# Router of a two-layer trunk: tokens turned ahead of the norm, root and shift in token layout, logits begun in the projection, first expert block by a 0/1 matrix product

## Chip, core and metric

One core of one Trainium2 chip runs the whole program in one launch. The metric is the device time of that launch in microseconds (us), the median of several runs. TensorE (PE) multiplies, VectorE (DVE), ScalarE (ACT) and GpSimd (POOL) do the rest, SyncE (SP) issues most transfers. ScalarE and GpSimd also issue transfers, in their own program order.

## What is computed

A trunk of two layers over T = 640 tokens (512 of an image grid, 128 of context) of width D = 1024. Each layer mixes tokens (convolution, attention, a gated delta rule), projects the result and adds it to x; then a modulated norm and a mixture of 16 experts follow. The change is about this second half:

```
modulated_norm(x, g, shift, scale) = rmsnorm(x, g) * (1 + scale) + shift
pg = softmax(x @ wg + bg)                    # 4 groups; the best one, g_sel
le = (x @ we + be)[group g_sel]              # its 4 experts; the best two, i_top
w_top = softmax(le)[i_top] / sum * pg[g_sel]
hid = silu(x @ w1[e]) * (x @ w3[e])
y = sum over the two experts of w_top * (hid @ w2[e])
xc = xc + gate * y
```

Here x is the normed token; scale, shift and gate come from a modulation product (six parts of D per layer, made in chunks of 512 columns). All is float32.

## The kernel before

x is kept transposed in SBUF (xT: 128 features by 8 tiles k by 640 tokens). Each engine has its own program, and semaphores order them: `need(signal, n)` is a wait of that engine, and what stands behind it in the program waits too.

The output projection (L1168 to L1190, matmuls L1177 and L1178) runs over m = 0..7 output tiles, each with 8 inner products of 512 and 128 columns in two PSUM slots; VectorE adds each to x (L2199, L2201) and ScalarE squares it into hT (L1422). Behind the loop TensorE forms the raw logits as eight products with a 32-column weight (L1198, L1199; four of them side by side in the array), then the sum of squares over features (L1202, L1203). ScalarE turns it into the reciprocal root, a row of 640 in all partitions (L1425, L1426); VectorE multiplies the logits by it (L2233) and x by it for k = 0..3 (L1847), GpSimd for k = 4..7 (L2493); ScalarE applies scale and shift (L1440, L1441). TensorE brings the logits into token layout (L1209), and VectorE chooses group and experts (L2257 to L2280, which sets sel_ready).

Then come the slots. TensorE counts ranks (L1217 to L1220); VectorE computes each token's row in a list sorted by expert and padded to blocks of 128 rows (L2293 to L2308), and a 0/1 matrix hot_row with hot_blk (to L2316), from which TensorE makes the token number of each row of the first four blocks (L1236, copied to idx at L2325). Meanwhile TensorE turns the normed tokens into token layout (L1231, 40 turns), ScalarE copies them to htok (L1735), and SP stores them to DRAM (hx, L705). When all five chunks are stored, GpSimd gathers the rows of blocks 0 and 1 from hx (L2500), scatters all tokens to their two rows of xs (L2510, ten transfers) and gathers blocks 2 and 3. TensorE turns a gathered block into feature layout (L1243) and ScalarE copies it (L1743).

The experts run as pairs of blocks. One pair is, on TensorE: up(0), up(1) (L1259, 16 products each), turn_hidden (L1265), turn_block for the next pair (L1243), down (L1274). ScalarE applies SiLU (L1752), VectorE multiplies (L2344). SP loads the weights of both blocks of a pair: the first block's expert is always 0, loaded early; the second block's is read from `blocks` (blocks_ready) and loaded at L672; those of the next pairs only when all scattered rows have landed (xs_written, L717).

In layer 0 three chunks of the modulation product (13, 14, 15) are left for this place: `mod_rows` (L788) multiplies, ScalarE copies, `mod_turn` (L794) turns. Chunk 13 is multiplied behind the logits, chunks 14 and 15 behind the index product. SP loads chunk 15 only when chunk 13 has been used (L697, L684). On ScalarE, the copies of blocks 0 and 1 are followed in layer 0 by the 17 parameter loads of the next layer (`issue(load_params(l + 1))`, L1385), and these by the loop over pairs.

## Time and profile before

| what | value |
|---|---|
| median of 3 runs | 1743.92 us (1742.61 to 1746.83) |
| span of the profiled execution, first to last instruction | 1734.3 us |
| TensorE busy | 1519.5 us (88%) |
| VectorE, ScalarE, GpSimd busy | 748.1, 452.7, 249.3 us |
| mean granted TensorE clock, of full | 0.923 |

The span leaves out what lies around the first and the last instruction. Busy shares are means over the whole span; the two stretches that the change touches lie at about 530 to 700 us (layer 0) and 1363 to 1530 us (layer 1). In the rows below, a timeline row is: start, duration, engine, line, operation, output and inputs, shape, number of instructions merged in the row, and in brackets the idle time before it and what ended it. ACTq and SPq rows are transfers being issued. A float32 product of TensorE shows as two instructions (two passes). PEclk is the granted clock: 0.50 is 1.2 GHz, 1.00 is 2.4 GHz.

### The profile page before, as it was taken

The page shows a single profiled execution, that of the slowest core. Times are in us where ns is not written, and L with a number is a line of the kernel's source. Part 1 is how long each engine was busy: PE and PEld are TensorE (multiplying, and loading weights), DVE is VectorE, ACT ScalarE, POOL GpSimd, SP SyncE. Part 2 cuts the span into 40 slices and gives each one's busy share as a digit, 9 for nine tenths or more (in the row PEclk, how much of TensorE's full clock was granted, in tenths as well). Part 3 has the DMA queues.
Part 4 walks back from the last instruction along what each step waited for, and adds up shares of the span by engine and source line. Part 5 has one row for each costly group of instructions (what it writes and reads, how often), then busy time and mean ns, then how long its engine had stood idle before and what let it go on. Part 6 is the DMA issues. An engine that isn't in the chain of part 4 may idle for free. (4 is left out here: it accounts for less than half of the span.)

```text
span 1734.3 us, 22640 instructions
## 1 busy us (share of the span) xinstructions
PE 1519.5 (88%) x8517; PEld 955.1 (55%) x8517; DVE 748.1 (43%) x1564; ACT 452.7 (26%) x887; POOL 249.3 (14%) x450
## 2 busy tenths in 40 slices
PE   6899999968979969999589999997888894899993
PEld 3555565548875544545355556655777553445443
DVE  2279633646752240111345984265576325011116
ACT  2211323352312131222141122334331203122212
POOL 0211200034520040000220000002453002200002
PEclk9899999968999969999799999996899997899996
DMA  9369975842321269999441205283313303999965
GB/s 335 124 189 293 253 221 184 298 93 36 55 98 61 97 229 375 362 371 360 185 168 49 97 25 158 80 317 86 53 27 76 112 0 156 374 394 365 369 243 193
DMA packets 112942, 327.82 MB, mean 189 GB/s; under 512 B 15205, under 2 KB 27815, under 8 KB 98007
## 3 DMA queue, kind: packets, MB, share of 16 engines
q1 hardware_dynamic: 79056, 250.23, 42.1%
q0 software_dynamic: 14080, 53.48, 9.6%
q10 hardware_dynamic: 19718, 22.92, 3.9%
q8 instruction: 59, 0.97, 0.2%
q14 instruction: 29, 0.23, 0.0%
HBM read 254.51 MB, written 68.13 MB: 186 GB/s over the span
## 5 line engine op out<-in xcount | busy, mean ns | idle before, releaser
L835 PE MATMUL ps<-hreg,ring 128*128 128x512 f32 x768 | 398.0, 600 | 5.6 <-ACT hreg L1441 5.6
L836 PEld LDWEIGHTS ps<-hreg,ring 128*128 128x128 f32 x768 | 147.1, 192 | 185.9 <-issue 185.9
L1259 PE MATMUL ps<-ring,tok 128*128 128x512 f32 x544 | 238.4, 596 | 0.3 <-issue 0.2
L1259 PEld LDWEIGHTS ps<-ring,tok 128*128 128x128 f32 x544 | 104.0, 192 | 131.3 <-issue 131.3
L836 PE MATMUL ps<-hreg,ring 128*128 128x128 f32 x768 | 148.3, 275 | 0.0
L1274 PE MATMUL ps<-ring,work 128*128 128x512 f32 x272 | 122.3, 592 | 0.0
L2344 DVE TENSOR_TENSOR work<-work,ps 128x256 f32<-128x256 f32 x34 | 14.3, 422 | 249.7 <-ACT work L1752 249.7
L835 PEld LDWEIGHTS ps<-hreg,ring 128*128 128x128 f32 x768 | 117.6, 193 | 7.5 <-issue 7.4
L1900 DVE SCALAR_TENSOR_TENSOR mixA<-cin_reg,small,mixA 128x655 f32<-128x655 f32 x120 | 107.1, 895 | 0.0
L2348 DVE COPY zs<-ps 128x1024 f32<-128x1024 f32 x34 | 41.6, 1224 | 120.8 <-PE ps L1274 120.8
L1914 DVE SCALAR_TENSOR_TENSOR tmp_reg<-mixb_reg,small,tmp_reg 128x642 f32<-128x642 f32 x96 | 84.7, 882 | 0.0
L1274 PEld LDWEIGHTS ps<-ring,work 128*128 128x128 f32 x272 | 49.1, 191 | 48.8 <-issue 48.8
L2520 POOL DMA_INDIRECT hreg<-ys,slots x10 | 10.3, 1029 | 405.3 <-ACTq L1780 402.9
L2456 POOL COPY dsm<-cst 128x128 f32<-128x128 f32 x10 | 3.1, 312 | 454.5 <-DMA ring<-diag_own 454.5
L1177 PE MATMUL ps<-dnT,ring 128*128 128x512 f32 x128 | 65.5, 594 | 0.0
L1243 PE MATMUL ps<-cst,tok 128*128 128x128 f32 x304 | 43.9, 291 | 23.1 <-DMA tok<-hx,idx 23.0
L1479 ACT ACTIVATE mixb_reg<-ps 128x512 f32<-128x512 f32 x24 | 14.3, 598 | 174.0 <-PE ps L836 174.0
L2199 DVE SCALAR_TENSOR_TENSOR xT<-ps,small,xT 128x512 f32<-128x512 f32 x16 | 12.0, 751 | 102.5 <-PE ps L1178 102.5
L1752 ACT ACTIVATE work<-ps 128x256 f32<-128x256 f32 x34 | 12.9, 383 | 156.4 <-PE ps L1259 156.4
L788 PE MATMUL ps<-ring,small 128*32 128x512 f32 x368 | 49.9, 668 | 3.5 <-DMA ring<-in_w_mod 2.5
L1243 PEld LDWEIGHTS ps<-cst,tok 128*128 128x128 f32 x304 | 39.7, 197 | 24.0 <-issue 13.3
L1743 ACT ACTIVATE tok<-ps 128x1024 f32<-128x1024 f32 x38 | 38.9, 1023 | 48.4 <-PE ps L1243 48.4
(367 smaller groups left out, 2474.3 us busy)
## 6 DMA issues: line engine op xcount, KB each, us to landing
ring<-in_w SPq DMA_DIRECT2D x102, 1024.0 KB, 9.0
ring<-in_w_mod SPq DMA_DIRECT2D x23, 2048.0 KB, 10.2
ring<-in_w_in SPq DMA_DIRECT2D x12, 2048.0 KB, 14.9
ys<-zs ACTq DMA_DIRECT2D x34, 512.0 KB, 7.8
tok<-xs SPq DMA_DIRECT2D x30, 512.0 KB, 11.3
xs<-zero POOLq DMA_DIRECT2D x8, 1792.0 KB, 19.7
ys<-zero POOLq DMA_DIRECT2D x8, 1664.0 KB, 18.3
ring<-diag_own SPq DMA_DIRECT2D x80, 128.0 KB, 5.2
```

What stands on the lines that cost most here:

```text
L788: ins = mm(bank(bnk)[32 * j:32 * j + 32], condT[:, k, :], w[:, k, :], start=k < 4, stop=k >= 4)
L835: mm(o[:, 0:TS], lhs(k), rhs(k)[:, 0:TS], start=k == 0, stop=k == nk - 1)
L836: ins = mm(o[:, TS:T], lhs(k), rhs(k)[:, TS:T], start=k == 0, stop=k == nk - 1)
L1177: mm(gslot(gg % 2)[:, 0:TS], lhs, mix(k)[0], start=k == 0, stop=k == KD - 1)
L1243: ins = turn(ps[:, a + P * k:a + P * (k + 1)], xg[q].rearrange("p (m k) -> p k m", k=KD)[:, k], ident)
L1259: ins = mm(bank(2 + q), xgT[q][:, k, :], w, start=k == 0, stop=k == KD - 1)
L1274: ins = mm(bank(4 + 2 * q + n), hidT[:, P * f:P * (f + 1)], ring[2][:, 2048 * q + D * f + 512 * n:2048 * q + D * f + 512 * n + 512], start ...
L1479: A_(stage[t % 2][:, DPAD:DPAD + TS], gslot(g % 2)[:, 0:TS], ACT.Copy)
L1743: A_(xgT[q], ps[:, a:a + D].rearrange("p (k n) -> p k n", k=KD), ACT.Copy).then_inc(xg_copied.sem, 1)
L1900: last[t] = count(V.scalar_tensor_tensor(mixA[:, t, :], src, w, mixA[:, t, :], ALU.mult, ALU.add))
L1914: ins = V.scalar_tensor_tensor(out, src, w, out, ALU.mult, ALU.add)
L2348: V.tensor_copy(ysb[q], ps[:, 2048 + 1024 * q:3072 + 1024 * q]).then_inc(y_out.sem, 1)
```

## The change

Logits: six of the eight raw products move into the projection, four ahead of m = 5 and two ahead of m = 7. Norm: ScalarE, during the projection, squares each tile of x into one of three buffers and writes hT = x * scale, without root and shift. TensorE sums squares into one column per token chunk (token layout), ScalarE makes the root of five columns, and VectorE multiplies the turned logits by it. Tokens: the 40 turns of hT stand ahead of the ranks; ScalarE copies them to htok, and VectorE multiplies by the root and adds the shift there (`shift_tokens`, two chunks behind its choice, three behind hot_blk). The shift is brought into rows by two stores to DRAM and two broadcast loads on SP's queue. First block: VectorE builds a 0/1 tile of 128 rows per chunk (hot_first), and TensorE makes the transposed block 0 as a product of htok with it, in place of gather and turn. Block 1 is gathered as before, but turned within the first pair, which is written out ahead of TensorE's loop. In layer 0 the three modulation chunks all follow the ranks. blocks_ready follows the 0/1 tiles.

```diff
+        squares = [rst, tmp_reg[:, 0:T], tmp_reg[:, T:2 * T]]
+        r_col = st[:, 0:NCH]
+        shift_row = [zs[:, :, :].rearrange("p a b -> p (a b)")[:, D * i:D * (i + 1)] for i in range(2)]
...
+        hot_first = tflat[:, 4096:4096 + T].rearrange("p (c m) -> p c m", c=NCH)
...
+                need(mod2_ready, 1)
+                for i in range(2):
+                    dst = bass.AP(tensor=shift_rows, offset=(l * 2 + i) * D, ap=[[1, P], [P, KD], [1, 1]])
+                    sp.dma_start(dst, mod[:, 24:24 + KD, i:i + 1], allow_slow_non_contiguous=True).then_inc(shift_moved.sem, 16)
+                need(shift_moved, 32)
+                need(mixc_ready, 4)
+                for i in range(2):
+                    src = bass.AP(tensor=shift_rows, offset=(l * 2 + i) * D, ap=[[0, P], [1, D]])
+                    sp.dma_start(shift_row[i], src).then_inc(shift_moved.sem, 16)
...
+                def raw_logits(k):
+                    need(mod2_ready, 2)
+                    need(gemm_out[k % 2], (G_OUT + k) // 2 + 1)
+                    j = slice(32 * (k % 4), 32 * (k % 4) + 32)
+                    mm(ps[j, 3072:3072 + TS], wrA[:, 0, k, :], xT[:, k, 0:TS], start=k < 4, stop=k >= 4)
+                    ins = mm(ps[j, 3072 + TS:3072 + T], wrA[:, 1, k, :], xT[:, k, TS:T], start=k < 4, stop=k >= 4)
+                    if k == KD - 1:
+                        ins.then_inc(logit_rows.sem, 1)
+
                 for m in range(KD):
                     gg = G_OUT + m
+                    if m == 5:
+                        for k in range(4):
+                            raw_logits(k)
+                    if m == KD - 1:
+                        for k in range(4, 6):
+                            raw_logits(k)
...
-                need(mod2_ready, 2)
-                for k in range(KD):
...
-                ins.then_inc(logit_rows.sem, 1)
-                need(sq_sum, 1)
-                mm(bank(4), ones, hT[:, 0, 0:TS], start=True, stop=True)
-                mm(bank(5, TC), ones, hT[:, 0, TS:T], start=True, stop=True).then_inc(norm_ss.sem, 1)
+                for k in range(6, KD):
+                    raw_logits(k)
+                need(sq_added, KD - 2)
+                mm(ps[:, 2048:2048 + NCH], zero[:, :], cst[:, C_ONE:C_ONE + NCH], start=True, stop=False)
+                for t in range(NCH):
+                    mm(ps[:, 2048 + t:2049 + t], rst[:, tokens(t)], cst[:, C_ONE:C_ONE + 1], start=False, stop=False)
+                need(sq_ready, 2 * KD)
+                for t in range(NCH):
+                    ins = mm(ps[:, 2048 + t:2049 + t], squares[1][:, tokens(t)], cst[:, C_ONE:C_ONE + 1], start=False, stop=t == NCH - 1)
+                ins.then_inc(norm_ss.sem, 1)
...
-                    o = ps[:, 2048 + 20 * t:2068 + 20 * t]
...
-                if l == 0:
-                    mod_rows(13, 7)
-                    mod_turn(13, later_rows[1], 3200)
+                need(gemm_out[0], G_MOE // 2)
+                need(gemm_out[1], G_MOE // 2)
+                for c_ in range(NCH):
+                    if c_ >= 2:
+                        need(ht_raw, c_ - 1)
+                    for k in range(KD):
+                        if c_ == 0:
+                            need(h_ready, KD + k + 1)
+                        o = 1024 * (c_ % 2) + P * k
+                        ins = turn(ps[:, o:o + P], hT[:, k, c_ * P:(c_ + 1) * P], ident)
+                    ins.then_inc(ht_turned.sem, 1)
...
-                need(h_ready, 2 * KD)
...
+                if l == 0:
+                    mod_rows(13, 4)
+                    need(ht_raw, NCH)
+                    mod_rows(14, 2)
+                    mod_turn(13, later_rows[1], 3200)
+                    mod_rows(15, 3)
+                    mod_turn(14, later_rows[0], 3208)
+                    mod_turn(15, later_rows[1], 3216)
...
                     up(0)
+                    if first:
+                        need(xf_loaded[1], 16)
+                        turn_block(1, 2048)
                     up(1)
-                    need(xf_loaded[0], 32)
+                    need(xf_loaded[0], 16)
...
-                need(ht_copied, NCH)
-                need(slots_ready, 1)
-                if l == 0:
-                    mod_rows(14, 2)
...
-                need(xf_loaded[0], 16)
-                turn_block(0)
-                need(xf_loaded[1], 16)
-                turn_block(1, 2048)
+                need(ht_raw, NCH)
+                for b in range(2):
+                    mm(bank(b), zero[:, :], hreg[:, 0:512], start=True, stop=False)
+                for c_ in range(NCH):
+                    need(sel_ready, 3 + c_)
+                    need(ht_copied, c_ + 1)
+                    for k in range(KD):
+                        ins = mm(ps[:, P * k:P * (k + 1)], htok[:, c_, :].rearrange("p (m k) -> p k m", k=KD)[:, k], hot_first[:, c_],
+                                 start=False, stop=c_ == NCH - 1 and k % 4 == 3)
+                ins.then_inc(xg_turned.sem, 1)
+                pair(0, first=True)
...
-                with pe.Fori(0, NPAIR) as pr:
+                with pe.Fori(1, NPAIR) as pr:
...
+                def scaled_tokens():
+
+                    need(mod2_ready, 1)
+                    for k in range(KD):
+                        need(gemm_out[k % 2], (G_OUT + k) // 2 + 1)
+                        if k >= 3:
+                            need(sq_added, k - 2)
+                        A_(squares[0 if k == 0 else 1 + (k + 1) % 2], xT[:, k, :], ACT.Square).then_inc(sq_ready.sem, 1)
+                        A_(hT[:, k, 0:TS], xT[:, k, 0:TS], ACT.Copy, scale=A[1][:, k, 0:1])
+                        A_(hT[:, k, TS:T], xT[:, k, TS:T], ACT.Copy, scale=A[1][:, k, 1:2]).then_inc(h_ready.sem, 1)
+                        if k == KD - 1:
+                            need(norm_ss, 2)
+                            step(A_(r_col, ps[:, 2048:2048 + NCH], ACT.Ln, scale=1.0 / D, bias=eps_c))
+                            A_(r_col, r_col, ACT.Exp, scale=-0.5).then_inc(norm_r.sem, 1)
...
-                norm(1)
+                scaled_tokens()
+                def copy_turned(c_):
+                    need(ht_turned, c_ + 1)
+                    A_(htok[:, c_, :], ps[:, 1024 * (c_ % 2):1024 * (c_ % 2) + D], ACT.Copy).then_inc(ht_raw.sem, 1)
+
+                for c_ in range(NCH):
+                    copy_turned(c_)
...
-                    for n, bnk in ((14, 2), (15, 3)):
+                    for n, bnk in ((13, 4), (14, 2), (15, 3)):
...
-                    ins = V.tensor_tensor(hT[:, 0, :], hT[:, 0, :], hT[:, k, :], ALU.add)
...
+                    if k >= 2:
+                        need(sq_added, k - 1)
+                    V.tensor_tensor(rst, rst, squares[1 + (k + 1) % 2], ALU.add).then_inc(sq_added.sem, 1)
...
-                add_square(KD - 1)
-                need(norm_r, 2)
                 need(logit_rows, 3)
-                V.tensor_tensor(lrow, ps[:, 3072:3072 + T], rst, ALU.mult).then_inc(logit_copied.sem, 1)
-                for k in range(4):
-                    norm_one(k)
+                V.tensor_copy(lrow, ps[:, 3072:3072 + T]).then_inc(logit_copied.sem, 1)
...
-                step(V.tensor_tensor(lr, ps[:, 2048:2148].rearrange("p (c n) -> p c n", c=NCH), crb, ALU.add))
+                need(norm_r, 2)
+                step(V.tensor_tensor(lr, ps[:, 2720:2820].rearrange("p (c n) -> p c n", c=NCH), wide(r_col, 20), ALU.mult))
+                step(V.tensor_tensor(lr, lr, crb, ALU.add))
...
+                def shift_tokens(c_):
+                    need(ht_raw, c_ + 1)
+                    need(shift_moved, 64)
+                    V.scalar_tensor_tensor(htok[:, c_, :], htok[:, c_, :], r_col[:, c_:c_ + 1], shift_row[c_ // 4], ALU.mult, ALU.add)\
+                        .then_inc(ht_copied.sem, 1)
+
+                for c_ in range(2):
+                    shift_tokens(c_)
...
+                for c_ in range(2, NCH):
+                    shift_tokens(c_)
+                need(ranks, 2)
+                V.tensor_copy(idx[:, :], ps[:, 3072:3076]).then_inc(slots_ready.sem, 1)
+                row_numbers = route_c[:, X_ROW:X_ROW + P]
+                for c_ in range(NCH):
+                    step(V.tensor_scalar(hot_first[:, c_], row_numbers, sl[:, c_:c_ + 1], None, ALU.is_equal))
+                    V.scalar_tensor_tensor(hot_first[:, c_], row_numbers, sl[:, NCH + c_:NCH + c_ + 1], hot_first[:, c_],
+                                           ALU.is_equal, ALU.add).then_inc(sel_ready.sem, 1)
...
-                need(ranks, 2)
-                V.tensor_copy(idx[:, :], ps[:, 3072:3076]).then_inc(slots_ready.sem, 1)
...
-                need(norm_r, 2)
-                for k in range(4, KD):
-                    G.tensor_tensor(hT[:, k, :], xT[:, k, :], rst, ALU.mult).then_inc(norm_xp.sem, 1)
...
-                first_rows_of(0)
                 first_rows_of(1)
+                first_rows_of(2)
...
-                settle(xg_turned, 1)
-                first_rows_of(2)
```

## Rows read from the trace of the kernel before

**Rows 1.** Windows, layer 1: us, PE PEld DVE ACT POOL busy, PEclk, DMA, GB/s.

```profile
1363.00:1426.00 63.00, 63.00 (x249) 35.41 (x249) 15.09 (x33) 7.48 (x10) 0.00 (x0) 1.00 0.01 2
...
1465.40:1478.60 13.20, 0.00 (x0) 0.00 (x0) 1.12 (x7) 0.00 (x0) 8.00 (x9) 0.52 0.93 341
```

**Rows 2.** Timeline, layer 1: start, us, engine, line, count, idle before.

```profile
1433.90 0.38 PE L1178 MATMUL ps<-dnT,ring 128*128 128x128 f32 x2
...
1434.22 1.09 PE L1198 MATMUL ps<-xT,work 128*32 128x512 f32 x8
...
1440.88 7.75 DVE L1847 TENSOR_TENSOR hreg<-xT,rst 128x640 f32<-128x640 f32 x4
...
1448.55 0.25 DVE L2257 TENSOR_TENSOR small<-ps,work 128x100 f32<-128x100 f32 x1
...
1453.54 0.24 DVE L2280 TENSOR_TENSOR small<-work 128x80 f32<-128x80 f32 x1
...
1460.74 2.05 PE L1231 MATMUL ps<-cst,hreg 128*128 128x128 f32 x16 [0.16 <-ACT dnT L1735]
...
1461.87 1.99 ACT L1735 ACTIVATE dnT<-ps 128x1024 f32<-128x1024 f32 x2 [0.22 <-PE ps L1231]
...
1462.71 0.20 DVE L2316 TENSOR_TENSOR work<-work 128x40 f32<-128x40 f32 x1
...
1462.97 2.40 PE L1236 MATMUL ps<-work 128*128 128x4 f32 x20 [0.18 <-DVE work L2316]
...
1468.16 1.01 POOL L2500 DMA_INDIRECT tok<-hx,idx  x1 [20.21 <-DMA hx<-dnT]
...
1478.64 4.03 PE L1243 MATMUL ps<-cst,tok 128*128 128x128 f32 x16 [13.27 <-DMA tok<-hx,idx]
...
1482.69 14.09 PE L1259 MATMUL ps<-ring,tok 128*128 128x512 f32 x32
...
1505.73 13.90 PE L1259 MATMUL ps<-ring,tok 128*128 128x512 f32 x32
...
1495.71 2.57 SPq L672 DMA_DIRECT2D ring<-in_w  x4
```

**Rows 3.** Timeline of layer 0, as in the group before.

```profile
600.66 0.38 PE L1178 MATMUL ps<-dnT,ring 128*128 128x128 f32 x2
...
632.07 5.34 PE L788 MATMUL ps<-ring,small 128*32 128x512 f32 x32
...
652.98 1.02 ACT L1743 ACTIVATE tok<-ps 128x1024 f32<-128x1024 f32 x1 [4.15 <-PE ps L1243]
...
665.05 3.68 ACTq L1385 DMA_DIRECT2D small<-in_router_we  x1
...
672.12 0.50 PE L1265 MATMUL ps<-cst,work 128*128 128x128 f32 x2 [3.12 <-DVE work L2344]
...
681.36 13.90 PE L1259 MATMUL ps<-ring,tok 128*128 128x512 f32 x32
```

**Rows 4.** Window of layer 1, TensorE: us, busy, clock, DMA, GB/s.

```profile
1483.00:1483.50 0.50, 0.50 (x2) 1.00 1.02 418
```

**Rows 5.** Timeline of TensorE in layer 1's solver: products of 128 columns.

```profile
1243.15 2.02 PE L1102 MATMUL ps<-ring 128*128 128x128 f32 x16 [0.27 <-ACT ring L1678]
```

**Rows 6.** Groups by line: busy us, mean ns, idle before.

```profile
L2369 DVE SCALAR_TENSOR_TENSOR hreg<-dnT,small,hreg 128x1024 f32<-128x1024 f32 x10 | 12.8, 1284 | 0.4
```

**Rows 7.** SP's waits in 1425 to 1520: us, times, longest.

```profile
SPq L717 <- DMA xs<-dnT,slots: 26.0, 1, 26.0
```

**Rows 8.** DMA issues in 1495 to 1499: count, KB, us to landing.

```profile
ring<-in_w SPq DMA_DIRECT2D x4, 1024.0 KB, 7.6
```

**Rows 9.** DMA issues in 595 to 690: count, KB, us to landing.

```profile
ring<-in_w_mod SPq DMA_DIRECT2D x1, 2048.0 KB, 7.8
```

**Rows 10.** One line's DMA issues: ns min/median/max, first, last start.

```profile
L1385 ACTq DMA_DIRECT2D tmp_reg<-in_conv_a_w x2: 272/681/1090, 2.1 to 655.6; - x2
```

**Rows 11.** Line L2510, the scatter's twenty DMAs.

```profile
DMA to landing us min/median/max: 10.8/13.2/16.5
```

More of the change, by code:

```diff
@@ L497, in build @@
         logits = signal("logits", 1)
[L498 to L502 removed]
+        rt_in = signal("rt_in", 2)
+        rt_exp = signal("rt_exp", 2)
+        sel_ready = signal("sel_ready", 2 + NCH)
         ranks = signal("ranks", 2)
@@ L510, in build @@
         xg_loaded = [signal(f"xg_loaded{i}", 16 * (NPAIR - 1), 16) for i in range(2)]
-        xf_loaded = [signal(f"xf_loaded{i}", 32) for i in range(2)]
+        xf_loaded = [signal(f"xf_loaded{i}", 16 + 16 * i) for i in range(2)]
         xg_turned = signal("xg_turned", NBLK + 2, 2)
@@ L1221, in _ @@
                 ins.then_inc(ranks.sem, 1)
-                need(h_ready, 2 * KD)
-                need(gemm_out[0], G_MOE // 2)
-                need(gemm_out[1], G_MOE // 2)
-                for c_ in range(NCH):
-                    if c_ >= 2:
-                        need(ht_copied, c_ - 1)
-                    for k in range(KD):
-                        o = 1024 * (c_ % 2) + P * k
-                        ins = turn(ps[:, o:o + P], hT[:, k, c_ * P:(c_ + 1) * P], ident)
-                    ins.then_inc(ht_turned.sem, 1)
+                if l == 0:
[6 more added lines that the diff above has]
+                    mod_turn(15, later_rows[1], 3216)
                 need(sel_ready, 2)
@@ L1244, in turn_block, with pair @@
                     ins.then_inc(xg_turned.sem, 1)
-                def pair(pr):
+                def pair(pr, first=False):
                     def at(n):
@@ L1416, in _, with first_norm @@
                     bias_copy(l)
-                def norm(n):
-                    for k in range(KD if n == 1 or l == 0 else 0):
-                        if n == 1:
-                            need(gemm_out[k % 2], (G_OUT + k) // 2 + 1)
+                def first_norm():
+                    for k in range(KD if l == 0 else 0):
                         A_(hT[:, k, :], xT[:, k, :], ACT.Square).then_inc(sq_ready.sem, 1)
-                    need(norm_ss, n + 1)
-                    lo = 0 if l == 0 and n == 0 else 2048
+                    need(norm_ss, 1)
+                    lo = 0 if l == 0 else 2048
```

59 lines of the change are left out of this document (16 added, 43 removed).

## The prediction

> **What bounds the kernel now.** I read the stage windows first. In the output projection TensorE is busy all 63 of 63 us at the full clock; behind it, ahead of the expert blocks, there is a stage in which it does nothing for 13 us at half clock while the DMA engines are busy [rows 1]. The timeline then gives the length of the whole hole. In layer 1 the projection ends at 1434.28 (1433.90 + 0.38) and the first expert product starts at 1482.69: 48.4 us. The reader should see three parts there: the router's choice (a chain ending with L2280 at 1453.78), the slot arithmetic (to L2316 at 1462.91), and the way of the tokens through DRAM (gather issued at 1468.16, block turned from 1478.64) [rows 2]. In layer 0 the hole runs from 601.04 (600.66 + 0.38) to the copy of block 1 at 652.98, 52 us, and the pair that follows stops once more: its hidden turn L1265 starts only at 672.12, because ScalarE first issues the next layer's 17 parameter loads, behind that copy and up to 668.73, some 15.7 us [rows 3]. What counts is the start of the second pair, from which TensorE runs without a gap: 71.5 us after the projection in layer 1 (1505.73), 80.3 in layer 0 (681.36). The change is worth what it moves these two points. All else in the 1734.3 us span I leave as it is; the span lies 9.6 us under the median of the runs, and I keep that distance. A difference under 0.3% (5.2 us) is about what a measurement can't tell from no change.
>
> **The change part by part** (times are us after the projection's new end, unless they are absolute).
>
> *Logits inside the projection.* Four of eight raw products go ahead of m=5, two ahead of m=7. One group costs 1.09 (L1198 [rows 2]) on an engine that has no gap there [rows 1]: 2 x 1.09 + 0.2 for the seams = +2.4 us on the path, in each layer. The last two follow the projection one after the other, since the last waits for its addition to x, and end at 2.3 (two groups and a seam).
>
> *Norm in token layout.* Removed: the 640-wide logarithm and root, the products of the raw logits and of x with it (the four VectorE products L1847 alone hold that engine 7.75 us ahead of L2257 [rows 2]), GpSimd's four, sixteen shifts on ScalarE, which fall beside these. Added on the path: 11 one-column products and 5 logit products, 32 passes; nearest row L1236, 20 passes in 2.40, 0.12 each = 3.8; with the semaphore steps they end at 6.5. Logarithm and root of five columns lie beside the logit products. The choice itself took 1448.55 to 1453.78, 5.2, plus one small instruction, 0.3: choice at 12.1 (before: 19.5, so 7.4 less, 5.0 after the 2.4).
>
> *Turns ahead of the choice.* 40 turns of raw tokens at 0.128 (L1231, 16 in 2.05 [rows 2]) to 0.25 (L1243, 16 in 4.03): 5.1 to 10.0 us from 6.5 on. I take 0.128 for most, ending at 12 to 13.5; ScalarE's copies of 1.0 keep up. VectorE now shifts two chunks behind its choice, 1.28 each [rows 6], until 14.7, while TensorE forms the ranks, for which VectorE had to wait before; the shifts fill that wait and no more. So hot_blk comes as far behind the choice as before, 9.1 (1453.78 to 1462.91 [rows 2]), at 21.2. Then three more shifts, 3.9: tokens ready at 25.1. From the last copy's end (1463.86) over the stores of hx to the gather's start it took 4.3 (1468.16) [rows 2]: 29.4, in absolute time 1466.1, 2.1 us earlier than before. The two stores and two loads of the shift rows stand on SP's queue ahead of the table load of route_c, with some 60 us of projection to land in; no row has four-byte elements, so I price them from 0 up to late by some us, and take 0. If that cover failed, every us would delay the shifted tokens by one.
>
> *First block by a product.* Removed: block 0's gather (10.5 us from 1468.16 to 1478.64). Added: two zeroing products of 512 columns (four passes of 0.43, the 32 of L1259 taking 13.90 [rows 2]: 1.7 us, 3.4 at half clock) and 40 products of 128 columns, 80 passes. Lower bound for a pass 0.117 (L1102, 16 in 2.02, the last lasting 0.27 [rows 5]), upper 0.25 (the turns at the low clock): 9.4 to 20. TensorE idles 6 us before this, so the index product L1236 starts at the low clock: 20 passes at up to 0.25, I take 4.6 instead of 2.40, to 25.8; zeroing 3.4, to 29.2; products mostly at full clock, 9.7; the copy 1.1: the first expert product at 40.0. In layer 1 that is 1476.7, 6.0 us earlier than before. VectorE's ten instructions for the 0/1 tile (128 columns; between 0.24 for 80, L2280, and 1.28 for 1024; I take 0.3 each with the step between) lie beside the zeroing and the products, which take 2 us a chunk against 0.6: nothing. Without that cover the products would wait up to 3 us. They do push blocks_ready to about 31, and with it the load of the second expert, which the pair needs at 49; so nothing either, while it lands within 16 us.
>
> *Block 1 inside the first pair.* Its gather starts at 29.4, and block 0's landed 10.5 us after its issue; it is needed at 40.0 + 7.0, so the first half of the pair hides it. But its turn (1.1) and ScalarE's copy (1.1) now stand between the two halves: the pair takes 25.3 instead of 23.0. Layer 1's second pair: 2.4 + 40.0 + 25.3 = 67.7, at 1502.0, 3.7 us earlier. It also needs weights: SP waits 26.0 us for all scattered rows and issues their loads at 1495.71 [rows 2, 7], which land 7.6 later [rows 8]. GpSimd starts 2.1 earlier, so 1495.7 - 2.1 + 7.6 = 1501.2. The two meet; **layer 1: -3.7**.
>
> *Layer 0.* The modulation products of chunk 13, once done while VectorE chose, now stand behind the ranks, and only then may SP load chunk 15 (ready at 16.6, 7.8 to land [rows 9], 24.5). Both used to be hidden. Chunk 15's rows (2.7 at least; 5.34 for two [rows 3], 3.5 at the low clock) and turns follow, to 31; index product, zeroing and products then end at 46.4; first expert product at 47.5, absolute 650.9, some 2 us earlier than before. Now the new wait: ScalarE copies block 1 only after the first half, 8.1 us into the pair, and the parameter loads stand behind that copy in its program, ahead of both SiLUs. From that copy to the hidden turn it was 19.1 (652.98 to 672.12): 27.2 after the pair's start, where TensorE is ready at 16.2. Eleven us of idling instead of three, with the clock lost: 0 to 2 us, I take 1. From the hidden turn to the next pair 9.2. Sum 2.4 + 47.5 + 27.2 + 1.0 + 9.2 = 87.3 against 80.3: **layer 0: +7.0**.
>
> Sum: 1743.9 - 3.7 + 7.0 = **1747.2 us**.
>
> **The rivals.**
> (1) *Faster: the parameter loads issue quickly.* The same loads took 0.27 us each at the kernel's start and 1.09 here [rows 10]. At 0.3 the 17 take 5 us, ScalarE needs 3.4 more (668.73 to 672.12), and the hidden turn starts at 16.5: layer 0 gets 2.4 + 47.5 + 16.5 + 9.2 = 75.6, -4.7, and the sum 1735.5. For it: the scatter is further on by then. Against it: the DMA engines are as full as before. The Trainium skill, DMA: Bandwidth & Descriptors, section Issuing engines are not separate DMA queues, holds that a sequencer's time for issuing is usually small beside the transfer, which would give this rival's time; the trace has 15.7 us of issuing [rows 3] and does not agree.
> (2) *Slower: the low clock during the turns.* TensorE does only narrow products between 2.3 and 6.5. If it falls to 1.2 GHz there and the 40 turns leave it so, they end at 16.5, and the ranks behind them, at half clock too, come 4.5 us after VectorE is ready for them: +4.5 in both layers, 1756.2. It decides as soon as the turns run at 0.25 throughout. Against it: 16 turns at the low clock (from 1478.64) were followed by full clock at 1483.0, when one product had begun [rows 2, 4]. The Trainium skill, TensorE: Matmul & The Clock Gate, section Part 4: PE-mode transpose, says that transposes don't engage the full clock, which would bring this rival about; that row speaks against it.
> (3) *Slower: the scattered rows land late in layer 1.* They took 10.8 to 16.5 us [rows 11]. With the long figure the second pair's weights come 5.7 later, at 1506.9, 4.9 after TensorE is ready: 1752.1. For it: the loads of the second expert now start after the scatter instead of before.
>
> **How the numbers follow.** The forecast 0.48, rival 1 0.17, rival 2 0.15, rival 3 0.15, others 0.05. The forecast's own range is 1743 to 1751 (2 us either way from the clock in the products, 2 from the landing of chunk 15, 1 from the end of the stall, not all at once). The range 1735 to 1757 reaches to all three rivals. Faster by over 0.3% (under 1738.7): most of rival 1 and a little of the rest, 0.18. Slower (over 1749.2): rivals 2 and 3 and the forecast's upper end, 0.37. Within: 0.45.
>
> **What would show it.** Right: layer 1's first expert product some 40 us behind the projection's end, with no DMA wait ahead of block 1's turn; in layer 0 TensorE idle about 11 us ahead of its first hidden turn, released by ScalarE after its queue of parameter loads, and a wait for the modulation load ahead of chunk 15's rows. Wrong: parameter loads of 0.3 us each (rival 1); turns at 0.25 throughout (rival 2); TensorE waiting for weights at the second pair of layer 1 (rival 3); or a wait for the shift rows, which I priced at nothing.

## The result, and the profile after

The changed kernel takes 1766.24 us (1760.08 to 1769.29, 4 runs) where the kernel before, run beside it, takes 1743.26: ratio 1.0122, 95% interval 1.0099 to 1.0145. It is **slower by 1.2%**, 23 us, and the forecast of 1747.2 with its range up to 1757 did not hold. The profiled execution has 1760.08 us and a span of 1758.3, 24.0 more than the span shown before. In all four runs the time lies 1.8 us above the span; so most of the 9.6 us that the prediction kept between span and median was no fixed surround, but a profiled execution quicker than the median run, as the one shown here is too.

First, where the 24.0 us lie. What stands ahead of the router is untouched, and yet it differs between executions: over the runs below whose projection is the same as the changed kernel's, the first projection ends anywhere from 602.9 to 614.8 us. So all positions here are counted from the end of the projection, as in the prediction. The table gives the start of the first and of the second pair behind it (first pair: the first expert product of it).

| us behind the projection's end | layer 0: first pair | layer 0: second pair | layer 1: first pair | layer 1: second pair |
|---|---|---|---|---|
| before | 52.2 | 80.3 | 48.4 | 71.4 |
| after, measured | 56.6 | 92.1 | 48.5 | 73.8 |
| after, predicted | 47.5 | 84.9 | 40.0 | 65.3 |

The two second pairs come 11.8 and 2.4 us later than before, and the projections are 2.45 us longer each (below): 19.1 of the 24.0. The other 4.9 lie in stretches that the change leaves alone, and such stretches move by as much between executions.

The timeline of TensorE in layer 1, which answers to [rows 2]: start, duration, engine, line, operation, output and inputs, shape, count, and in brackets the idle time before and what ended it.

```profile
1456.04 0.38 PE L1207 MATMUL ps<-dnT,ring 128*128 128x128 f32 x2
...
1461.26 1.27 PE L1237 MATMUL ps<-work 128*128 128x20 f32 x10
...
1467.98 1.09 PE L1249 MATMUL ps<-cst,hreg 128*128 128x128 f32 x8 [0.19 <-ACT dnT L1770]
1468.90 0.35 PE L1253 MATMUL ps<-small,cst 128*128 128x80 f32 x2
...
1476.76 4.43 PE L1270 MATMUL ps<-work 128*128 128x4 f32 x20 [6.44 <-DVE work L2363]
1481.05 3.76 PE L1332 MATMUL ps<-hreg,zero 128*128 128x512 f32 x4
1484.60 19.17 PE L1337 MATMUL ps<-tok,dnT 128*128 128x128 f32 x80
1504.97 7.11 PE L1293 MATMUL ps<-ring,tok 128*128 128x512 f32 x16 [1.21 <-ACT tok L1785]
...
1530.23 2.31 PE L1293 MATMUL ps<-ring,tok 128*128 128x512 f32 x5
```

The projection ends at 1456.42; logits (L1237), turns (L1249), ranks (L1253), index product (L1270) and zeroing (L1332) come within about 1 us of where they were expected. Then stands the row that was not: the 80 passes of block 0's product (L1337) take 19.17 us, 0.24 each, where 9.7 had been taken. The clock is not the cause. The windows (length, busy time and count of each engine, granted clock, DMA share, GB/s) of the projection, as in [rows 1], and of the product in either layer:

```profile
1386.00:1449.00 63.00, 63.00 (x263) 34.93 (x262) 13.90 (x29) 11.40 (x21) 0.00 (x0) 1.00 0.06 18
1484.60:1503.70 19.10, 19.10 (x81) 18.98 (x79) 2.46 (x11) 0.00 (x0) 11.04 (x12) 0.94 0.90 340
642.60:661.60 19.00, 19.00 (x81) 18.88 (x79) 2.78 (x12) 0.00 (x0) 9.76 (x11) 0.97 0.99 380
```

The clock is at 0.94 and 0.97 of full, and the weight loads (second engine, PEld) fill the time as much as the products do: 18.98 of 19.10 us. In the projection they fill 35 of 63. The view of one line gives the duration of its loads in ns, minimum, median and maximum. For the product:

```profile
L1337 PEld LDWEIGHTS ps<-tok,dnT x160: 334/336/338, 641.7 to 1503.2; 128*128 128x128 f32 x160
```

And for the expert products:

```profile
L1293 PEld LDWEIGHTS ps<-ring,tok x544: 186/190/191, 662.9 to 1703.1; 128*128 128x128 f32 x182
```

The same 128x128 load takes 336 ns here and 190 there. What differs to the eye is the access: `htok[:, c_, :].rearrange("p (m k) -> p k m", k=KD)[:, k]` takes every eighth element of a row. The timeline of layer 0, which answers to [rows 3]:

```profile
605.93 0.39 PE L1207 MATMUL ps<-dnT,ring 128*128 128x128 f32 x2
...
630.77 3.22 PE L802 MATMUL ps<-ring,small 128*32 128x512 f32 x16 [6.01 <-DMA ring<-in_w_mod]
...
642.53 19.14 PE L1337 MATMUL ps<-tok,dnT 128*128 128x128 f32 x80
...
662.88 7.11 PE L1293 MATMUL ps<-ring,tok 128*128 128x512 f32 x16 [1.21 <-ACT tok L1785]
...
677.01 2.20 ACTq L1421 DMA_DIRECT2D small<-in_w_in  x1
...
679.24 4.58 ACTq L1421 DMA_DIRECT2D small<-in_router_we  x1
...
687.22 0.70 PE L1299 MATMUL ps<-cst,work 128*128 128x128 f32 x2 [8.03 <-DVE work L2398]
...
689.42 4.62 PE L1308 MATMUL ps<-ring,work 128*128 128x512 f32 x8
...
698.43 1.88 PE L1293 MATMUL ps<-ring,tok 128*128 128x512 f32 x4
```

Here the reader sees the two new waits that were forecast, 6.0 us for modulation chunk 15 and 8.0 us ahead of the first hidden turn, behind ScalarE's parameter loads (from 670.92 up to 683.82), with the slow product between them.

### The profile page after: what moved, and what is told of

Read it like the earlier page. It is cut to its first block and busy times, and to the rows that moved or that the text cites. A ratio compares the mean times of both kernels' runs of the same rounds, so it can differ in the third digit from the quotient of the medians.

```text
span 1758.3 us, 23054 instructions
## 1 busy us (share of the span) xinstructions
PE 1565.7 (89%) x8705; PEld 997.5 (57%) x8705; DVE 749.3 (43%) x1586; ACT 446.9 (25%) x887; POOL 232.2 (13%) x440
## 3 DMA queue, kind: packets, MB, share of 16 engines
q8 instruction: 62, 1.02, 0.3%
## 5 line engine op out<-in xcount | busy, mean ns | idle before, releaser
L2510 POOL COPY dsm<-cst 128x128 f32<-128x128 f32 x10 | 3.1, 308 | 459.0 <-DMA ring<-diag_own 459.0
L1794 ACT ACTIVATE work<-ps 128x256 f32<-128x256 f32 x34 | 12.9, 383 | 151.2 <-PE ps L1293 151.2
L2518 POOL TENSOR_TENSOR dsm<-dsm 128x120 f32<-128x120 f32 (+4 forms) x150 | 48.2, 321 | 11.8
L1380 PE MATMUL ps<-cst,hreg 128*128 128x128 f32 x80 | 16.3, 372 | 36.0 <-DVE hreg L2423 36.0
```

Source lines behind the costliest of these rows:

```text
L2518: ins = G.tensor_tensor(rest, rest, prod, ALU.subtract)
```

## The experiments

Each is an edit of the changed kernel unless it says otherwise. Ratios are to the kernel before, with their 95% interval; the changed kernel itself stands at 1.0122.

**Weights side by side.** ScalarE's copy reorders the token row, so that tile k lies in one piece; the turns of a gathered block and VectorE's shifts follow the new order (their lines are left out here):

```diff
-A_(htok[:, c_, :], ps[:, a:a + D], ACT.Copy)
+A_(htok[:, c_, :].rearrange("p (k m) -> p k m", k=KD), ps[:, a:a + D].rearrange("p (m k) -> p k m", k=KD), ACT.Copy)
...
-ins = mm(ps[:, P * k:P * (k + 1)], htok[:, c_, :].rearrange("p (m k) -> p k m", k=KD)[:, k], hot_first[:, c_],
+ins = mm(ps[:, P * k:P * (k + 1)], htok[:, c_, P * k:P * (k + 1)], hot_first[:, c_],
```

> The changed kernel, but ScalarE's copy writes the token rows tile by tile, so that the 128 weight columns of each product of block 0 lie side by side instead of eight elements apart (the block turns read them side by side too; the result is the same). Theory, the distance between the weights sets the pass: a weight load of 336 ns becomes one of about 192 (the other products' loads), a pass 0.126 instead of 0.24 (L1102: 16 in 2.02), the 80 passes 10.1 us instead of 19.1. Layer 0 gains 9.0. In layer 1 the first expert product comes 9.0 earlier, but the second pair then meets its weights, which SP asks for only at 1512.2, when the scattered rows have landed: gain 8 to 9. Sum 1766 - 17.5 = 1748.5. Rival, the passes are slow from the DMA traffic on the same rows or from adding to PSUM regions in turn: 19.1 us as now, 1766.

Measured: 1751.47 us, ratio 1.0042 (1.0017 to 1.0067), some 14 us less than the changed kernel. The view of the product's line in this kernel:

```profile
L1337 PEld LDWEIGHTS ps<-tok,dnT x160: 192/192/337, 638.1 to 1481.2; 128*128 128x128 f32 x160
```

The timeline of its TensorE in layer 1, then a window of the product in layer 0:

```profile
1472.05 9.54 PE L1337 MATMUL ps<-tok,dnT 128*128 128x128 f32 x80
```
```profile
639.00:648.50 9.50, 9.50 (x81) 9.43 (x79) 2.81 (x12) 0.00 (x0) 7.06 (x9) 0.94 0.94 317
```

A load takes 192 ns, a pass 0.119, the product 9.54 us instead of 19.17, and layer 0's first pair starts 9.6 us earlier (47.0). The window shows the DMA engines nearly as full as they were, 0.94 against 0.99, so their traffic was not the cause; nor was PSUM, which is written as before. The waits of TensorE in layer 1 (total, times, longest) have one new row:

```profile
PE ps L1293 <- DMA ring<-in_w: 4.8, 1, 4.8
```

The second pair waits 4.8 us for weights, as expected: SP asks for them only when the scattered rows have landed. The gain in layer 1 was smaller than expected all the same (second pair at 71.9 instead of 73.8). Part is the clock, which fell during the logit products there (L1237 took 2.30 instead of 1.27), and part a new cost for VectorE: its shifts now read the shift row eight elements apart. Two of them in the timeline of the changed kernel:

```profile
617.92 2.47 DVE L2323 SCALAR_TENSOR_TENSOR dnT<-dnT,small,zs 128x1024 f32<-128x1024 f32 x2
```

And two in this one, where a single shift takes 2.09 us in the median instead of 1.28:

```profile
1453.88 4.08 DVE L2325 SCALAR_TENSOR_TENSOR dnT<-dnT,small,zs 128x1024 f32<-128x1024 f32 x2
```

**How far apart.** One kernel with another distance in each token chunk:

```diff
+if c_ == 0: ins = mm(o, htok[:, c_, P * k:P * k + P], hot, ...)                                   # side by side
+if c_ == 1: ins = mm(o, htok[:, c_, 256 * (k // 2):...].rearrange("p (m s) -> p s m", s=2)[:, k % 2], hot, ...)
+if c_ == 2: ins = mm(o, htok[:, c_, 512 * (k // 4):...].rearrange("p (m s) -> p s m", s=4)[:, k % 4], hot, ...)
+if c_ == 3: ins = mm(o, htok[:, c_, :].rearrange("p (m s) -> p s m", s=8)[:, k], hot, ...)
+if c_ == 4: ins = mm(o, hot, htok[:, c_, :].rearrange("p (m s) -> p s m", s=8)[:, k], ...)        # exchanged
```

> The changed kernel with another distance between the weights in each of the five token chunks of block 0's product: side by side, 2, 4 and 8 elements apart, and in the fifth chunk the operands are exchanged (the 0/1 tile as weights, the tokens 8 elements apart as the moving side). Block 0 then holds its features in another order, so only the durations of these products in layer 0 are read. Theory, the distance of the weights: 0.13 us a pass for the first chunk, 0.24 for the fourth, the second and third between them, and 0.13 for the fifth. Rival, DMA traffic or PSUM: all five alike at 0.24. A third, the distance on either side costs: the fifth slow as well.

Measured, in the groups of layer 0 (busy us of 16 passes, mean ns of one, idle before). Lines L1340 to L1348 are the five chunks in order:

```profile
L1346 PE MATMUL ps<-tok,dnT 128*128 128x128 f32 x16 | 4.0, 402 | 0.0
L1344 PE MATMUL ps<-tok,dnT 128*128 128x128 f32 x16 | 3.9, 397 | 0.0
L1348 PE MATMUL ps<-dnT,tok 128*128 128x128 f32 x16 | 3.9, 411 | 0.0
...
L1340 PE MATMUL ps<-tok,dnT 128*128 128x128 f32 x16 | 2.6, 327 | 0.0
L1342 PE MATMUL ps<-tok,dnT 128*128 128x128 f32 x16 | 2.0, 281 | 0.0
```

The loads of three of these lines, from the views of the lines:

```profile
L1342 PEld LDWEIGHTS ps<-tok,dnT x32: 196/196/197, 647.3 to 1491.5; 128*128 128x128 f32 x32
...
L1344 PEld LDWEIGHTS ps<-tok,dnT x32: 311/329/329, 649.2 to 1495.1; 128*128 128x128 f32 x32
...
L1348 PEld LDWEIGHTS ps<-dnT,tok x32: 189/209/209, 656.7 to 1502.5; 128*128 128x128 f32 x32
```

Two elements apart cost nothing (0.125 a pass, load 196 ns); four cost as much as eight (0.24; 329 ns). The first chunk's 2.6 us were run in part at half clock (granted clock 0.50 from 644 to 646 us). The fifth chunk decides between the theories: its loads are quick (209 ns), and its passes take 0.24 all the same, at the full clock. So the third one holds, the distance costs on either side. On the side of the weights the cost comes between two and four elements; the moving side was tried at eight alone. The Trainium skill, SBUF — State Buffer, section Door 1: The DMA port swizzle, explains such a step: reads run at full rate while at least two in succession fall into the same line of 16 bytes, and each new line costs. Two float32 elements apart there are two reads to a line, four apart one, so the step measured is where that rule puts it; the Trainium skill's figure there, that four float32 elements may be stepped free, is not what was measured (329 ns against 192).

**Block 0 gathered again.** The product, its zeroing and its 0/1 tiles undone; the rest of the change kept.

```diff
-for b in range(2): mm(bank(b), zero[:, :], hreg[:, 0:512], start=True, stop=False)
-for c_ in range(NCH): ...  mm(..., hot_first[:, c_], ...)
+need(xf_loaded[0], 16)
+turn_block(0)
...
-first_rows_of(1); first_rows_of(2)
+first_rows_of(0); first_rows_of(1)
```

> The changed kernel with its product for block 0 undone: block 0 is gathered and turned as in the kernel before (the 0/1 tiles of 128 rows and the zeroing are gone too), block 1 still turned inside the pair. Theory, the product is the costlier way: the first gather starts where it does now (640.3 in layer 0, 1484.0 in layer 1), lands 10.5 later, is turned in 4.0 and copied in 1.1, so the first expert product comes 7 us earlier in layer 0 and 5 in layer 1: 1766 - 12 = 1754. Rival, the lost time lies ahead of the product (narrow products, turns, shifts), and gather and product cost the same: 1763 to 1769.

Measured: ratio 1.0030 (1.0007 to 1.0052), 16 us less than the changed kernel. The first pairs start at 41.7 and 40.5, the second at 81.8 and 68.4. As a way to block 0 the product with its weights eight apart was worse than the gather that it replaced. That the product with its weights side by side is better than the gather is not shown: their intervals, 1.0017 to 1.0067 (which pays for slower shifts as well) and 1.0007 to 1.0052, overlap. The first pair of layer 0 takes 40.1 us, though, not 35.5: its first half runs in part at the low clock behind the wait for the rows (granted clock 0.50 from 656.5 to 662 us; 9.8 us instead of 6.9 to the turn of block 1), and the wait ahead of its hidden turn has grown from 8.0 to 9.8.

**The parameter loads earlier.**

```diff
+act.wait_ge(mod_turned, ROUTER_MODS[-1] + 1)
+issue(load_params(l + 1))
 copy_tokens(0, 0)
 copy_tokens(0, 1, 2048)
-act.wait_ge(mod_turned, ROUTER_MODS[-1] + 1)
-issue(load_params(l + 1))
```

> The changed kernel, but ScalarE issues the next layer's 17 parameter loads in layer 0 ahead of the copy of block 0, while TensorE is at block 0's product, instead of behind the copy of block 1. Theory, the 8.0 us for which the hidden turn of layer 0 waits, and the low clock behind it, come from these loads standing ahead of the SiLUs: the first pair of layer 0 takes 25.3 us as in layer 1 instead of 35.6, 1766 - 10.3 = 1756. Rival, the first pair waits for something else that takes the loads' place (the scattered rows, the weights of the second pair), or the loads in their new place hold up the copy of block 0: under 3 us, 1763 to 1766.

Measured: ratio 1.0026 (1.0008 to 1.0045). In the profiled execution the first pair of layer 0 takes 25.3 us, exactly layer 1's; its timeline shows no wait ahead of the hidden turn (L1299):

```profile
651.81 2.45 ACTq L1421 DMA_DIRECT2D small<-in_router_we  x1
...
689.66 0.39 PE L1299 MATMUL ps<-cst,work 128*128 128x128 f32 x2
```

All 17 were issued in 8.8 us (645.49 to 654.26), most of it beside the index product and the zeroing. In total the runs gained more, some 16 us, than the 10.3 that the pair shows. The profiled execution can't explain the rest: it took 1761.00 us where the median is 1751.60, and its first pair starts 2.9 us later than the changed kernel's (59.5), as TensorE ran at the low clock ahead of the product (granted clock 0.50 from 638.4 to 653 us). It may lie in the loads, whose time in their old place varies much: 12.9 us to issue in the changed kernel's execution, 18.4 in that of the logits behind the projection (below), where the hidden turn waits 13.5 instead of 8.0. That is argued, not shown.

**Chunk 13 behind the logits again.**

```diff
 ins.then_inc(logits.sem, 1)
+if l == 0: mod_rows(13, 6)
...
-mod_rows(13, 4)          # behind the ranks
```

> The changed kernel, but in layer 0 chunk 13 of the modulation product stands behind the logits again, ahead of the turns. Theory, its place behind the ranks delays the load of chunk 15 (issued 15.9 us after the projection's end, TensorE then waits 6.0 for it): issued at 8, it lands before chunk 14 is done, and the index product of layer 0 starts some 7 us earlier, at 22 instead of 29.4 behind the projection. About 7 us less than the changed kernel in all. Rival, the turns and ranks that now stand behind chunk 13 come 1.8 us later and push the slots, or the load lands late anyway among the stores of hx: 0 to 3 us.

Measured: 1763.66 us, ratio 1.0088 (1.0064 to 1.0113). The index product starts at 22.7 instead of 29.4 and the wait for chunk 15 is gone, as expected; but the second pair comes only 4.0 earlier (88.1). The first pair grew from 35.5 to 37.7, since its first half ran in part at the low clock (8.80 us instead of 7.11), and the wait behind the parameter loads is still there (8.2). In the total the gain is not clear: the interval overlaps that of the changed kernel (1.0099 to 1.0145).

**Raw logits behind the projection.**

```diff
-if m == 5: ... raw_logits(k) for k in range(4)
-if m == KD - 1: ... raw_logits(k) for k in range(4, 6)
...
-for k in range(6, KD): raw_logits(k)
+for k in range(KD): raw_logits(k)
```

> The changed kernel with one part undone: all eight raw logit products stand behind the projection again, four side by side. Theory, the last two products inside and behind the loop end no earlier than all eight behind it, since they wait for the last tile's addition to x: the projection is 2.4 us shorter in each layer and nothing behind it comes later, 4.8 us less in all. Rival, the logits now end later by the two groups: the choice moves by 1.2 to 2.4 us and the gain is 0 to 2.

Measured: 1761.77 us, ratio 1.0088 (1.0061 to 1.0116), 4.5 to 6 us less. That is the size that the theory had, but this interval too overlaps the changed kernel's. In the changed kernel the two groups take 1.24 and 1.21 us of the projection, and the last two products end 2.4 us behind it; with all eight behind it, side by side, they end 2.4 behind it too. In layer 1 nothing behind comes later (second pair at 73.9). In layer 0 of the profiled execution it does: the first pair at 58.1 instead of 56.6, the second at 99.7 instead of 92.1, most of it the parameter loads, 18.4 us to issue instead of 12.9.

**The scatter ahead of the gathers**, on top of weights side by side.

```diff
+for c_ in range(NCH): settle(ht_copied, c_ + 1); ...  # ten scatters
 need(slots_ready, 2)
 settle(hx_stored, 16 * NCH)
 first_rows_of(1); first_rows_of(2)
-for c_ in range(NCH): settle(ht_copied, c_ + 1); ...
```

> The kernel with plain weights (e1_plain_weights), and GpSimd scatters all tokens before it gathers blocks 1 and 2, instead of behind these gathers and behind the wait for hx. Theory, layer 1's second pair there waits 4.8 us for weights that SP asks for only when all scattered rows have landed: the scatter starts some 10 us earlier and takes this wait away, 4.8 us less than e1_plain_weights in layer 1, nothing in layer 0. Rival, block 1's gather, now behind ten scatters, lands too late for its turn inside the first pair, and the wait only moves there.

Measured: ratio 1.0009 (0.9987 to 1.0032). Layer 1's wait for weights is gone, but the rival holds: block 1's rows now come late, its turn waits, and the half pair behind it runs in part at the low clock (8.67 instead of 7.11). Layer 1's second pair starts at 73.5, no earlier than with the wait (71.9). The timeline of TensorE there:

```profile
1496.45 1.97 PE L1277 MATMUL ps<-cst,tok 128*128 128x128 f32 x8 [3.84 <-DMA tok<-hx,idx]
```

**Six edits together**: the five above (not the gather, not the distances) and the zeroing products ahead of the index product.

> Six edits of the changed kernel together: plain weights, parameter loads ahead of the copy of block 0, chunk 13 behind the logits, raw logits behind the projection, scatter ahead of the gathers, and the two zeroing products ahead of the index product, where TensorE waits. Theory, the costs add: layer 0's second pair comes 28 us earlier (9 product, 7 chunk 15, 10.3 parameter loads, the rest zeroing) and layer 1's 12.8 (9 and 3.8), both projections are 2.4 shorter: 1766 - 45.6 = 1720.6, some 25 us less than the kernel before. Rival, covers fail as the path gets shorter (the parameter loads hold up the copy of block 0, the second expert's weights land late): 1725 to 1735.

Measured: 1741.13 us, ratio 0.9978 (0.9956 to 1.0001). Some 20 us short of the theory; the rival's first cover failed, and by far more than it said. The path is now so short that the parameter loads are issued while GpSimd scatters, and the last one alone takes 18.02 us. Block 0's product ends at 640.3, and ScalarE copies it at 653.70, in the timeline:

```profile
635.64 18.02 ACTq L1415 DMA_DIRECT2D small<-in_router_we  x1
...
653.70 1.02 ACT L1780 ACTIVATE tok<-ps 128x1024 f32<-128x1024 f32 x1 [31.89 <-issue]
```

That is layer 0 alone. Layer 1, which has no such loads, fell short as well: its second pair starts at 71.4 where the theory gives 61.0. The first pair is at 41.2, and behind it TensorE waits 3.2 us for block 1's rows and runs the next half at a lower clock (8.59 instead of 7.11), as with the scatter ahead of the gathers.

**Two repairs.** Shift rows stored in tile order (sixteen small stores instead of two), so that VectorE reads them side by side; parameter loads on GpSimd's queue.

```diff
+for b in range(KD):
+    dst = bass.AP(tensor=shift_rows, offset=(l * 2 + i) * D + P * b, ap=[[1, P // KD], [P // KD, KD], [1, 1]])
+    sp.dma_start(dst, mod[b:P:KD, 24:24 + KD, i:i + 1], ...).then_inc(shift_moved.sem, 16)
...
 first_rows_of(3)
+for dst, src in load_params(l + 1): G.dma_start(dst, src).then_inc(prm_later, 16)
```

> The changed kernel with its two largest new costs repaired: weights side by side as in e1_plain_weights, but with the shift rows stored in that order too, so that VectorE reads them side by side; and the parameter loads on GpSimd's queue, behind its last gather, instead of ScalarE's. Theory, the product gains 9.0 in each layer, layer 0's first pair takes 25.3 instead of 35.5, and 4.8 are given back in layer 1, where the second pair waits for weights: 1766 - 23.5 = 1742.5, level with the kernel before. Rival, GpSimd's loads are late for layer 1 or hold up other transfers: 1750 or more.

Measured: 1742.20 us, ratio 0.9973 (0.9950 to 0.9995), the total that the theory had, by another split. Layer 1's second pair starts at 65.0, what the prediction had given it (65.3). Layer 0's first pair takes 30.6: its hidden turn waits no longer, but the second pair waits 5.2 us for weights. The wait that had been expected in layer 1 came in layer 0, whose first pair also starts at 50.0, 2.4 later than a gain of 9.0 would have it, as the stretch ahead of the product ran at the low clock.

**The second set**: both repairs, chunk 13, logits and zeroing, and the scatter in two parts around the gather of block 1.

> The two repairs of e12_two_repairs, and chunk 13 behind the logits, the raw logits behind the projection, zeroing ahead of the index product, and GpSimd's scatter in two parts (chunks 0 and 1 ahead of the wait for hx, then the gather of block 1, then the rest and the gather of block 2). Theory, the first expert product comes 38 us behind the projection in both layers and the pair takes 25.3, so the second pair starts at 63, where it was 80.3 and 71.4 in the kernel before: 25 us less than the kernel before, 1720. Rival, block 1's rows or the second expert's weights land too late for the shorter path: 1725 to 1735.

Measured: **1720.62 us** (1718.59 to 1728.71), ratio 0.9865 (0.9837 to 0.9893), 1.35% faster than the kernel before. First pairs at 38.1 and 38.7, second at 67.9 and 63.9. Layer 1 is where the theory put it. Layer 0 comes 4.0 later, since TensorE waits there 2.4 us for the rows of block 2 and runs the next products in part at the low clock (L1307 4.83 us instead of 3.60). Its timeline:

```profile
644.12 7.11 PE L1292 MATMUL ps<-ring,tok 128*128 128x512 f32 x16 [1.21 <-ACT tok L1782]
...
663.05 1.59 PE L1276 MATMUL ps<-cst,tok 128*128 128x128 f32 x8 [2.42 <-DMA tok<-hx,idx]
```

**The kernel before with the parameter loads on GpSimd**, to see what of that gain isn't the change's.

> The kernel before, with nothing of the change, but the parameter loads on GpSimd's queue behind its last gather. Theory, these loads cost it the 5.2 us by which its first pair of layer 0 (28.2) is longer than that of layer 1 (23.0): 5 us less than the kernel before. Rival, the pair waits for its rows or weights anyway: no difference.

Measured: 1743.52 us, ratio 0.9984 (0.9963 to 1.0005). Its second pair of layer 0 comes at 75.5 instead of 80.3, as expected; in the total that is at the edge of what can be told. So the move of these loads by itself explains a small part of the second set's gain; how the rest divides between the product, the scatter's order and the smaller edits was not tried one by one, and neither was this set with a gather in the product's place.

## Why the prediction missed

*The failed step* is one term of the sum, the pass of block 0's product. The prediction gave it bounds, 0.117 (L1102, [rows 5]) to 0.25 (the turns at the low clock), 9.4 to 20 us for all, and took 9.7, "products mostly at full clock". Measured: 19.14 and 19.17. The upper bound held the value, but under the wrong heading: the prediction let the clock alone decide between the ends, and the clock was indeed nearly full. What decided was the distance between the elements, which the weights side by side showed (9.54 us, 0.119 a pass, within 2% of the lower bound). The row taken as the nearest, L1102, reads its operands side by side. The rows of before that read tokens eight apart are the turns of a gathered block (L1243), and in time distance is free for a turn: at full clock eight of them take 1.05 us in the changed kernel (L1277), and 1.04 where the rows lie side by side. But the trace of before had a sign. The weight loads of these turns, and of the turns L1231, whose weights lie side by side:

```profile
L1243 PEld LDWEIGHTS ps<-cst,tok x304: 185/193/230, 645.8 to 1684.9; 128*128 128x128 f32 x152
...
L1231 PEld LDWEIGHTS ps<-cst,hreg x80: 137/142/370, 623.0 to 1462.4; 128*128 128x128 f32 x80
```

193 ns in the median against 142; with the rows side by side the first falls to 141 (L1277 with weights side by side). The distance lengthens a turn's load but not the turn; with a product it lengthens both. No row that was read from the trace of before is a product with such operands, and the right conclusion would have been to keep the upper end in the range: with 20 instead of 9.7 in each layer, 1747.2 + 2 x 10.3 = 1767.8. The range had only 2 us either way for it. That the two products' excess, 2 x 9.45 = 18.9, equals the miss of 19.0 is partly luck: the other terms of the two stretches came out 3.2 us better, and 5 us were lost outside (below).

*Logits inside the projection*: +2.4 a layer forecast, 1.24 + 1.21 measured; with them undone the gain in the runs is of that size, though not clear of the noise.

*Norm, choice, turns, slots*: choice at 12.1 forecast, 11.7 measured (both layers); turns to end at 12 to 13.5, measured 12.6; hot_blk 21.2, measured 20.3; index product 4.6, measured 4.43, zeroing 3.4, measured 3.76. The shift rows were never waited for.

*Block 1 inside the pair*: 25.3 forecast, 25.3 measured in layer 1 (1504.97 to 1530.23), with no DMA wait ahead of its turn.

*Layer 0*: first expert product 47.5 forecast, 56.6 measured; the product alone is 9.4 of these 9.1, the rest came out a little better. The 46.4 in the forecast does not follow from its own terms, 31 + 4.6 + 3.4 + 9.7 = 48.7; it needs the index product at 2.4. Measured were 3.39 for it and 3.76 for the zeroing, behind modulation rows done at 29.4. The hidden turn was to come 27.2 behind the pair's start with 11 us of idling; it came at 24.3 with 8.0, since the loads took 12.9 us to issue instead of 15.7. The low clock behind it cost 2.0 instead of 1.0 (11.2 us to the next pair instead of 9.2). Sum 92.1 instead of 84.9: 7.2 of miss, 8.5 in layer 1. The remaining 5 us between the forecast and the profiled span lie outside both stretches.

*Rival 1* (quick parameter loads) fell in its size, not in its direction: 15 of the 17 took 0.27 to 0.55 us, but the last two 2.20 and 4.58. The price of 0.3 each came from one load. The dear one, the last of the 17, took 5.66 us at the kernel's start too (its 3.68 is that of [rows 3]), in the trace of before:

```profile
L1385 ACTq DMA_DIRECT2D small<-in_router_we x2: 3682/4670/5657, 11.7 to 665.1; - x2
```

In the six edits together all 17 took 30.6 us. The Trainium skill's rule cited for this rival (DMA: Bandwidth & Descriptors, section Issuing engines are not separate DMA queues) compares the issuing with the transfer itself; no row gives the landing of these loads, so neither these times nor the 15.7 us that the prediction held against it, a sum over 17 issues, decide it.

*Rival 2* (turns at the low clock) came for a while. Four windows of the changed kernel's layer 0, the first with the logit products, the others with the turns:

```profile
611.00:612.20 1.20, 1.20 (x13) 1.20 (x13) 0.00 (x0) 0.47 (x2) 0.00 (x0) 1.00 0.00 0
612.30:613.40 1.10, 1.10 (x11) 1.10 (x11) 0.83 (x4) 0.00 (x0) 0.00 (x0) 0.80 0.00 0
613.60:616.40 2.80, 2.80 (x15) 2.80 (x15) 2.39 (x14) 2.05 (x2) 0.00 (x0) 0.50 0.00 0
616.60:618.90 2.30, 2.06 (x20) 1.82 (x18) 2.13 (x8) 1.94 (x2) 0.00 (x0) 1.00 0.03 7
```

The clock fell to 0.50 as the turns began, and rose to 1.00 while TensorE did next to nothing but turns, so the rival's "throughout" did not come. The ranks started at 12.5, 0.8 behind the choice, and VectorE had its first two shifts to do until 14.1. The Trainium skill's rule cited for this rival (TensorE: Matmul & The Clock Gate, section Part 4: PE-mode transpose) is not borne out by that rise.

*Rival 3* (rows land late in layer 1) did not show, because the slow product gave them 9.5 us more. With the product repaired it came: 4.8 us in layer 1, or 5.2 in layer 0.

## What to carry to other kernels

Price a new product by a row whose operands lie in memory as the new ones do, element distance included; look at its weight loads too, not only at its passes; and where there is no such row, keep the dear end in the range instead of choosing by the clock. Reorder data once in the copy that already moves them (ScalarE's copy out of PSUM did it at no cost) and check who else reads them in the new order. When a path is shortened, look at what else is queued on the engines beside it: here gain after gain moved the wait to the parameter loads, the scattered rows or a gather, and even the last set still waits 2.4 us for block 2's rows in layer 0.

## What the runs showed of the hardware

- A product of TensorE with float32 weights four or eight elements apart takes 0.24 us a pass of 128 columns at full clock instead of 0.12, and so does one whose moving operand is eight apart; weights two apart are free (0.125). Turns don't pay in time (1.05 against 1.04 for eight), though their loads take 193 ns instead of 141.
- VectorE pays too: with one operand eight elements apart a shift of 1024 columns took 2.09 us instead of 1.28. ScalarE's copy out of PSUM took 1.02 us with its source eight apart and without.
- The time to issue a small transfer isn't a property of the transfer: the load of router_we took ScalarE 1.13 to 18.02 us, the most where GpSimd scattered beside it. That is not all of it, as at the kernel's start, with no scatter beside it, it took 5.66 us in the kernel before and 6.46 in the changed one. On GpSimd's queue, behind the scatters, it took 0.90 to 0.93.
